# Second mixer: its input normalised during the first half's output projection, and one matmul form for the second half

## What was changed

During the first half's B2, VectorE and ScalarE remake the 16 tiles of R[1]: VectorE adds the two parts and multiplies by rinv, ScalarE copies the result to the high part, VectorE subtracts for the low part. `renewed` says which tile is made in which step: none in steps 0 to 7 of iteration 0, one in each of steps 0 to 7 of iteration 1, and one in every other of steps 8 to 15 in both. In the second half the first 12 pieces of each B1 iteration are then multiplied in the form with 512 columns, and their tiles, already normalised, are folded by a reduction (`sum_halves`) instead of being multiplied by rinv; the z tiles lose their multiplication by rinvh. The factor 0.5 that rinvh held moves to the tanh's scale and to the group norm's epsilon.

```diff
+        def renewed(ph, it, q):
+            if ph["name"] != "B2" or ph["half"]:
+                return ()
+            if it == 0:
+                return (q // 2 - 4,) if q >= 8 and q % 2 == 0 else ()
+            return (4 + q,) if q < 8 else (8 + q // 2,) if q % 2 == 0 else ()
...
     # TensorE
-                    if ph["name"] not in WIDE and not (ph["name"] == "B1" and q >= 12 or gate):
+                    if ph["name"] not in WIDE and not (ph["name"] == "B1" and (q >= 12 or ph["half"]) or gate):
                         mm = three(dst[:, 0:SEQ], ...)
...
+                    if name == "B1" and ph["half"]:
+                        base, ready = 0, un_ready
...
     # ScalarE, step q, after hi(p + LEAD)
+                        for k in renewed(ph, it, q):
+                            if k == 0:
+                                act.wait_ge(w_used, ph["piece0"])
+                            act.wait_ge(un_mid, k + 1)
+                            nc.scalar.activation(R[1][:, 0, k, :], swi_u[:, k % 2, :], ACT.Copy).then_inc(un_hi, 1)
...
-                    nc.scalar.activation(cth[:, j % 2, :], zt[:, j, :], ACT.Tanh).then_inc(z_t, 1)
+                    nc.scalar.activation(cth[:, j % 2, :], zt[:, j, :], ACT.Tanh, scale=0.5 if ph["half"] else 1.0
+                                         ).then_inc(z_t, 1)
...
     # VectorE, step q, after lo(p + LEAD) and the two additions to h
+                        for k in renewed(ph, it, q):
+                            t_ = swi_u[:, k % 2, :]
+                            if k > 1:
+                                dve.wait_ge(un_ready, k - 1)
+                            own.link(V.tensor_tensor(t_, R[1][:, 0, k, :].bitcast(F32), R[1][:, 1, k, :].bitcast(F32), ALU.add))
+                            V.tensor_tensor(t_, t_, rinv[:], ALU.mult).then_inc(un_mid, 1)
+                            if k:
+                                renewed_low(k - 1)
+                            if k == KT - 1:
+                                renewed_low(k)
...
+                def renewed_low(k):
+                    dve.wait_ge(un_hi, k + 1)
+                    V.tensor_tensor(R[1][:, 1, k, :], swi_u[:, k % 2, :], R[1][:, 0, k, :].bitcast(F32), ALU.subtract
+                                    ).then_inc(un_ready, 1)
...
+                def sum_halves(number, dst):
+                    V.tensor_reduce(dst, bank[number][:].rearrange("p (s t) -> p t s", s=2), mybir.AxisListType.X, ALU.add
+                                    ).then_inc(bank_free, 1)
...
-                                V.tensor_tensor(cpad[:, nt % 2, 3:3 + SEQ], src, rinv[:], ALU.mult).then_inc(bank_free, 1)
+                                if ph["half"]:
+                                    sum_halves(BANKS4[nt % 4], cpad[:, nt % 2, 3:3 + SEQ])
+                                else:
+                                    V.tensor_tensor(cpad[:, nt % 2, 3:3 + SEQ], src, rinv[:], ALU.mult).then_inc(bank_free, 1)
...
-                                fold(BANKS4[q // 2 % 4], zt[:, j, :])
-                                V.tensor_tensor(zt[:, j, :], zt[:, j, :], rinvh[:], ALU.mult).then_inc(bank_free, 1)
+                                if ph["half"]:
+                                    sum_halves(BANKS4[q // 2 % 4], zt[:, j, :])
+                                else:
+                                    fold(BANKS4[q // 2 % 4], zt[:, j, :])
+                                    V.tensor_tensor(zt[:, j, :], zt[:, j, :], rinvh[:], ALU.mult).then_inc(bank_free, 1)
```

More of the change, by code:

```diff
@@ L219, in trunk @@
         uh_done, u_ready = sem("uh_done"), sem("u_ready")
+        un_mid, un_hi, un_ready = sem("un_mid"), sem("un_hi"), sem("un_ready")
         tile_square = sem("tile_square")
@@ L1369, in group_var @@
                     dve.wait_ge(gstat_mm, group + 1)
-                    own.link(V.tensor_scalar(grms[:], bank[7][:, 0:SEQ], 1.0 / 512, EPS, ALU.mult, ALU.add))
+                    eps = EPS * 4 if ph["half"] else EPS
+                    own.link(V.tensor_scalar(grms[:], bank[7][:, 0:SEQ], 1.0 / 512, eps, ALU.mult, ALU.add))
                     V.reciprocal(grms[:], grms[:]).then_inc(gvar_done, 1)
@@ L1377, in group_norm @@
                                                in1=grms[:], op0=ALU.mult, op1=ALU.mult).then_inc(yn_done, 1)
-                steps(dve, ph, body, own, {"A1": 14, "B1": 25, "F1": 6, "PL": 0, "F2": 4}.get(name, 8))
+                steps(dve, ph, body, own, {"A1": 14, "B1": 21 if ph["half"] else 25, "B2": 8 if ph["half"] else 20, "F1": 6, "PL": 0, "F2": 4}.get(name, 8))
                 own.close()
```

## What the kernel has to compute

```python
def rmsnorm(x, g):
    y = x * rsqrt(mean(x * x, axis=-1) + NORM_EPS)
    return y * g

def ssd_mixer(u, w_in, conv_w, conv_b, dt_bias, a_log, d_skip, norm_g, w_out):
    zxbcdt = u @ w_in                       # z: 4096, xbc: 6144, dt: 64 columns
    xbc = silu(causal_dwconv(xbc, conv_w, conv_b))
    dt = softplus(dt + dt_bias)
    y = ssd_scan(xs, dt, -exp(a_log), Bm, Cm) + d_skip[:, None] * xs
    y = y * silu(z)                         # 8 groups of 512 channels
    yg = yg * rsqrt(mean(yg * yg, axis=-1) + NORM_EPS)
    return (yg * norm_g) @ w_out

h = h + ssd_mixer(rmsnorm(h, norm_mix_g[1]), ...)
```

## The kernel as it stood

| | |
|---|---|
| Median of three runs | 2682.77 us (2681.07 to 2683.3) |
| The profiled execution | 2680.27 us, its span 2678.3 us |
| PE busy | 2657.5 us, 99% of the span |
| DVE busy | 1990.3 us, 74% |
| ACT busy | 1394.7 us, 52% |
| Share of PE in the chain that ended last | 94% |

### One profiled run, no edit

The page is one execution under the profiler, slowest core; times in us unless marked ns, Lnnn a source line. Parts: engine busy times, 40 slices in busy tenths (PEclk is TensorE's granted clock), DMA queues, the critical chain, the costliest instruction groups (busy, mean ns, idle before and its releaser), DMA issues.

```text
span 2678.3 us, 47933 instructions
## 1 busy us (share of the span) xinstructions
PE 2657.5 (99%) x16895; PEld 2398.1 (90%) x16895; DVE 1990.3 (74%) x2767; ACT 1394.7 (52%) x1924; POOL 295.8 (11%) x335
## 2 busy tenths in 40 slices
PE   9999999999999999999999999999999999999998
PEld 8999888888888888899998999988888888888887
DVE  7788766655666677888896788978666566667776
ACT  6776444444444445557664566644444444444454
POOL 3002300000000021100001000032000000001211
PEclk9999999999999999999999999999999999999999
DMA  6555555556655556555555555555555665555564
GB/s 229 177 182 186 184 194 189 190 174 191 204 189 188 193 187 199 187 175 186 185 194 181 197 181 186 188 183 189 189 189 177 186 208 188 189 188 178 185 202 138
DMA packets 157053, 502.53 MB, mean 188 GB/s; under 512 B 16848, under 2 KB 25360, under 8 KB 156816
## 3 DMA queue, kind: packets, MB, share of 16 engines
q1 hardware_dynamic: 156864, 501.04, 56.9%
q10 hardware_dynamic: 80, 0.07, 0.0%
HBM read 498.88 MB, written 2.16 MB: 187 GB/s over the span
## 4 chain that ended last, share of the span: by engine, by line
PE 94%; DVE 3%; ACT 1%; issue 1%; POOL 0%; DMA 0%; DVEq 0%; SPq 0%; ACTq 0%; POOLq 0%
PE bank L409 51%; PE bank L411 26%; PE bank L391 5%; PE bank L393 5%; PE bank L392 5%; DVE wlo L914 1%; DVE arena L1118 0%; ACT whi L616 0%; PE bank L577 0%; PE bank L581 0%; PE bank L579 0%; PE bank L566 0%; DVE rinvh L968 0%; DMA wraw<-in_A 0%; DMA h<-in_xT 0%
## 5 line engine op out<-in xcount | busy, mean ns | idle before, releaser
L409 PE MATMUL bank<-R,whi 128*128 128x512 f32 x5984 | 2083.4, 393 | 0.0
L411 PE MATMUL bank<-R,wlo 128*128 128x256 f32 x5984 | 1673.2, 280 | 0.0
L914 DVE TENSOR_TENSOR wlo<-wraw,whi 128x1024 fp32r<-128x1024 f32 (+2 forms) x1008 | 1164.0, 1161 | 555.8 <-ACT whi L616 554.6
L616 ACT ACTIVATE whi<-wraw 128x1024 fp32r<-128x1024 f32 (+2 forms) x1008 | 984.1, 983 | 887.7 <-PE bank L411 792.3
L409 PEld LDWEIGHTS bank<-R,whi 128*128 128x128 f32 x5984 | 1120.3, 187 | 250.6 <-DVE wlo L914 0.4
L411 PEld LDWEIGHTS bank<-R,wlo 128*128 128x128 f32 x5984 | 1129.8, 189 | 0.1
L391 PE MATMUL bank<-R,whi 128*128 128x256 f32 x1376 | 392.5, 285 | 2.9 <-DVE R L985 1.2
L393 PE MATMUL bank<-R,wlo 128*128 128x256 f32 x1376 | 389.6, 283 | 0.0
L392 PE MATMUL bank<-R,whi 128*128 128x256 f32 x1376 | 389.4, 283 | 0.0
L391 PEld LDWEIGHTS bank<-R,whi 128*128 128x128 f32 x1376 | 262.5, 191 | 6.4 <-DVE wlo L914 3.1
L392 PEld LDWEIGHTS bank<-R,whi 128*128 128x128 f32 x1376 | 262.5, 191 | 0.2
(11 more groups left out here) (183 smaller groups left out, 1323.7 us busy)
## 6 DMA issues: line engine op xcount, KB each, us to landing
wraw<-in_F SPq DMA_DIRECT2D x352, 512.0 KB, 3.3
wraw<-in_B SPq DMA_DIRECT2D x224, 512.0 KB, 3.3
wraw<-in_A SPq DMA_DIRECT2D x96, 512.0 KB, 3.6
wraw<-in_F SPq DMA_DIRECT2D x128, 384.0 KB, 3.1
wraw<-in_F SPq DMA_DIRECT2D x128, 320.0 KB, 3.2
wraw<-in_PL SPq DMA_DIRECT2D x64, 512.0 KB, 4.1
arena<-cs_rows SPq DMA_DIRECT2D x8, 1024.0 KB, 5.8
arena<-in_gates SPq DMA_DIRECT2D x8, 512.0 KB, 3.5
```

Of the source, the lines that this page charges most:

```text
L409: nc.tensor.matmul(dst.rearrange("p (s t) -> p s t", s=2), whi[:, q % RING, cols], src[:, :, k, :], start=first, stop=False)
L411: mm = nc.tensor.matmul(dst[:, 0:SEQ], wlo[:, q % RING, cols], src[:, 0, k, :], start=False, stop=last)
L616: nc.scalar.activation(whi[:, slot, 0:w * BLOCK], wraw[:, slot, 0:w * BLOCK], ACT.Copy).then_inc(w_hi, 1)
L914: V.tensor_tensor(wlo[:, slot, 0:w * BLOCK], wraw[:, slot, 0:w * BLOCK], whi[:, slot, 0:w * BLOCK].bitcast(F32), ALU.subtract).then_inc(w_ ...
```

## On the chip

The kernel needs nearly the same time, 0.2% more.

The changed kernel takes 2686.33 us, the median of 21 runs (2684.66 to 2689.15), against 2680.94 us for the kernel before, also of 21: 5.4 us slower, a ratio of 1.002 with a 95% interval of 1.0014 to 1.0026. Its profiled execution took 2685.84 us, its span is 2683.8 us.

What follows compares the result with a forecast made beforehand. It took TensorE to bound the kernel, its matmuls covering all 45 us of the first B2's window. Cheaper matmuls -5, stall +11 and longer reduction +1 gave about +7 us: 2690 us, range 2680 to 2697.

Steps and rivals of the forecast that it cites:

- The ring: First B2, iteration 1's first eight steps: low part, two tile operations, copy, next high part; 3.7 us against 2.76, 0.9 lost each.
- The size of the stall: First B2: TensorE was to stall about 11 us in all, after about 6 us of prepared pieces were used.
- the additions to h: First B2, steps 8 to 15: two VectorE additions, 0.85 us a step; two steps take about 6.7 us against 5.5.
- steps and pairs: First B2: eight single steps of iteration 1 lose 0.9 us each; four two-step pairs in each iteration lose 1.2 each.
- the lead: First B2: pieces prepared ahead in the ring of slots, about 6 us; iteration 0's four pairs use 4.8 of it.
- The cheaper form: Second half's B1: 384 blocks move from three 256-column matmuls to the 512-column form, 0.0125 us each, about 5 us gained.
- What B1 takes from it: Second half's B1: the longer reduction (about 0.68 us for 0.41) loads VectorE while pieces come faster, perhaps 1 us more.
- The other side: First B2: prepared pieces absorb nearly all the excess, the 512-column gain shows whole, 2678 us; no separate chance given.

## Afterwards

### Why the prediction came out right, and where its terms did not

The forecast was 2690 us with a range of 2680 to 2697, slower; the kernel took 2686.33, which is 5.4 slower. That ratio, 1.002, lies on the border between two outcomes to which the forecast gave 0.30 and 0.64, within 0.2% and slower by more, and its interval holds both. The main cause is the one it named: in the first B2, ScalarE and VectorE wait for each other within each step that remakes a tile, so that the low parts of the weights come late and TensorE stalls for 6.0 us. It is shown by two runs. (Below, the stretch is the time from the scan products of the first half's last group to those of the second half's last group in the profile: 337.4 us before, 342.4 after.) With ScalarE's copy moved one step later and VectorE's work unchanged the kernel took 2680.01 us, against 2682.04 for the kernel before on that chip, and TensorE did not wait there; with the remake alone, and the second half multiplied as before, it took 2688.38 us, 6.3 over the kernel before, and its stretch was 6.0 longer.

- **The ring.** The forecast read, from the order of the instructions, that ScalarE holds the next high part back until the tile is made while VectorE makes the low part ahead of the tile. It held: a step took 3.45 us against TensorE's 2.77, though VectorE was busy for only 27.83 of 36.7 us there.
- **The size of the stall: mis-sized.** It was put at 11 us and measured 6.0. The forecast added up printed durations with an allowance for hand-overs: 3.7 us a step and 6.7 us for two steps with the additions to h. They took 3.45 (1476.55 to 1480.00) and 6.17 (1485.52 to 1491.69). Printed durations overlap where nothing waits: the low part is listed with 1.23 us and VectorE's next operation starts 1.14 after it; an operation of 0.42 us is followed after 0.34. The excess is so 0.7 a step instead of 0.9, and 0.6 a pair instead of 1.2. The forecast's steps and pairs come to some 17 us, of which it let a lead of 6 (the pieces prepared ahead of TensorE) cover a part. By the starts of the low parts, the excess came to 11.8 up to the last wait, and the lead covered 5.8: the lead was sized rightly, the steps and pairs were not.
- **The cheaper form.** It was put at 5 us for the second B1. At least 4.5 are there: with the cheaper form, no remake and a convolution step fewer for VectorE the stretch fell from 337.4 to 333.0 us.
- **What B1 takes from it: mis-sized.** The forecast allowed 1 us for the longer reduction. With the form alone, and no remake, the stretch shrank by only 1.7 us, so 2.7 of 4.5 are lost. VectorE and ScalarE need 42.9 us (43.0 before the change, both in iteration 1) from one group's scan products to the sixth convolution tile of the next, and before the change TensorE needed as long: the tile was done at 1596.75 and TensorE came to use it at 1597.00. A faster TensorE only waits for that tile, 0.5 to 0.8 us in each of iterations 1 to 3. Taking the reduction's extra length away gave back 0.4; taking a convolution step from VectorE, or the square root with its table loads from ScalarE, gave back 2.7 or 1.9 of the stretch, and TensorE waited no more. So the term left out a way through both engines that was as long as TensorE's own work. The busy shares hid this: they said that TensorE was at 99% before.
- **The other side**, that the lead (the pieces prepared ahead of TensorE in the weights' slots) absorbs nearly all of the ring's excess, did not happen: the lead lasted from the first remade tile (VectorE at 1429.58) to 1467.47, and then every piece or pair waited.

The two errors went opposite ways: 5 us too much stall, and 2.3 too much gain left over (4 forecast, 1.7 measured). That the sum came out near is in part luck. One remainder stays open: 6.0 us of stall less 1.7 us of gain is 4.3, and the stretch of the changed kernel is 5.0 longer. The traces show where most of that 0.7 lies. Beside the run with the form alone, TensorE takes 62.3 us in place of 62.0 from the scan's first product in iteration 1 of the second B1 to that in iteration 2, and 15.9 in place of 15.6 from the one in iteration 3 to the end of the stretch, though it waits no longer than there. In the first of these its blocks start 0.353 us apart from 1604 to 1618, where an iteration later they start 0.347 apart; why is not known.

On TensorE's busy time, the Trainium skill (Perfetto Trace Analysis, Identifying the Most-Contended Engine) says that the busy share of matmuls is no good measure of how close a kernel is to its limit, since matmuls are pipelined, and names the busy share of weight loads as one of two to use instead. This case agrees: over the stalled 36.7 us TensorE's busy time falls by 10% (36.70 to 33.11), the weight loads' by 16% (32.09 to 26.89) and the matmuls by 16% (213 to 179), and 16% of 36.7 is the 6 us that were lost.

### What to carry to other kernels

When an engine that prepares data in order takes on a second job that hands back and forth with another engine, follow one step around both queues and add up what is between one preparation and the next; if the sum is over the consumer's pace, move one hand-over a step later so that it waits for something already done. Before a bounding engine is made faster in a stretch, look at when its other inputs arrive there, not at busy shares: here a tile that was done 0.25 us ahead of its use left the engine nearly nothing to gain, and of the 4.5 us that the cheaper form can give, 2.7 were lost to waiting for such tiles.

### What the runs showed of the hardware that was not expected

- VectorE's listed durations overlap by about 0.1 us where the next operation waits for nothing: 1.23 listed and 1.14 from start to start, 0.42 and 0.34. Where the next reads the result and waits for it, the start comes 0.45 to 0.46 us after an operation listed with 0.42.
- Three matmuls of 256 columns on a block and one of 512 with one of 256 stream the same 768 columns, yet in the trace before the blocks start 0.360 and 0.347 us apart, and 384 blocks in the cheaper form gave 4.5 us, 12 ns a block.
- The table loads of ScalarE stand in the trace with 1283 ns each, and the operation after one starts 0.02 us behind it (load at 1577.70, operation at 1579.00). The Trainium skill (ScalarE: Activation LUTs, What ACT_TABLE_LOAD costs) gives the same 1283 ns and a drain of about 1380 ns behind it; no such gap shows here.
